# Splitting the k and v projection at token 1024 instead of token 640, with other PSUM banks for the first projection segments

### What is the reference?

```python
h = rms_norm(x, attn_norm_w)
q, k, v, gate_b, gate_c, u = split(h @ w_in)          # 2048 -> 1024, 256, 256, 1024, 1024, 1024
attn = banded_attention(q, k, v, sink_logits)          # |t-s| <= 128, 8 query heads, 2 kv heads
conv = gate_b * dwconv3(gate_c * u, mix_conv_w, mix_conv_b)
x = x + concat(rms_norm(attn), rms_norm(conv)) @ w_out
h = rms_norm(x, ffn_norm_w)
g = dwconv3(h @ w_gate, ffn_conv_w, ffn_conv_b)        # 2048 -> 5632
x = x + (silu(g) * (h @ w_up)) @ w_down
return rms_norm(x, final_norm_w)
```

### What was edited?

The two parts become tokens 0 to 1023 and 1024 to 1281. In the first part k takes four banks with 512 columns each and v the other four with eight groups; in the second k takes banks 0 and 1 with 258 columns and v banks 4 and 5 with three groups. The last group of v has only two real tokens; its 128-wide window would reach past the end of a chunk, so chunk 14 of it is now done behind chunk 15's two-column matmul. The first segments go to banks 2, 3, 0, 1 in this order, instead of 0, 1, 2, 3, and the first two wait only for the evictions of the first part's k. The ring of x buffers has 8 buffers of 1024 columns instead of 12 of 642, and the waits of the loads of w_kv and of the first two weight blocks of the segments stand at other pieces.

```diff
@@ -41,7 +41,7 @@
 assert R1BC + 5136 <= MIXT
 KRAW = SQ
 assert KRAW + 10256 <= R1BC
-NXB = 12
+NXB = 8
 WBUF = REST
 R2 = REST + 32768
 UBUF = R2
...
@@ -77,10 +77,10 @@
 SM_ONESF = 2160
 
 
-SEGX = [(0, 640), (640, 642)]
-KP = [0, 320, 640, 961]
-KN = [320, 320, 321, 321]
-VT = [[0, 1, 2, 3, 4], [5, 6, 7, 8, 9, 10]]
+SEGX = [(0, 1024), (1024, 258)]
+KP = [[0, 512], [1024]]
+KN = [512, 258]
+VT = [[0, 1, 2, 3, 4, 5, 6, 7], [8, 9, 10]]
 W_BLOCKS = [128 * hh for hh in range(8)]
 for _g in range(8):
     W_BLOCKS += [3584 + 128 * _g, 2560 + 128 * _g, 1536 + 128 * _g]
...
@@ -357,7 +357,7 @@
     def load_win(i):
         sl = i % 8
         if i < 6:
-            e.wait_ge(s.sq1, 30 if i == 4 else 32)
+            e.wait_ge(s.sq1, 20 if i == 4 else 28)
         elif i < 12:
             e.wait_ge(s.v_mm, 2)
         else:
@@ -389,8 +389,8 @@
         e.dma_start(out=m.wdb[b].rearrange("p a b -> p (a b)"), in_=dt["w_down"][k]).then_inc(s.d_wd[b], 16)
 
     for q in range(8):
-        if q >= 2:
-            e.wait_ge(s.sq1, 2 * q - 3)
+        if q >= 3:
+            e.wait_ge(s.sq1, 2 * q - 5)
         e.dma_start(out=m.wkv[:, 2 * q:2 * q + 2, :].rearrange("p a b -> p (a b)"), in_=dt["w_kv"][q]).then_inc(s.d_wk[q], 16)
     e.dma_start(out=m.ident, in_=dt["ident"][:, :]).then_inc(s.d_id, 16)
     e.dma_start(out=m.kmask[0:1, :], in_=dt["kmask"][:, :]).then_inc(s.d_km, 16)
@@ -446,25 +446,28 @@
         x_piece(16 * sg + kc)
         if sg == 0 and kc % 2 == 0:
             e.wait_ge(s.d_wk[kc // 2], 16)
+        if sg == 1 and kc == 0:
+            e.wait_ge(s.kraw, 1)
         for g in range(2):
-            if sg == 1 and kc == 0:
-                e.wait_ge(s.kraw, g + 1)
-            for h in range(2):
-                c0, n = KP[2 * sg + h], KN[2 * sg + h]
-                bk = 2 * g + h
+            for h, c0 in enumerate(KP[sg]):
+                n = KN[sg]
+                bk = 2 * g + h if sg == 0 else g
                 ins = e.matmul(ps[:, bk * 512:bk * 512 + n], lhsT=m.wkv[:, kc, 128 * g:128 * g + 128], rhs=m.h1T[:, kc, c0:c0 + n],
                                start=(kc == 0), stop=(kc == 15))
         if kc == 15:
             ins.then_inc(s.k_mm, 1)
-        order = (0, 1, 2, 3, 4, 5) if kc < 15 else (1, 0, 3, 2, 5, 4)
-        for jj in order if sg == 1 else [q for q in order if q < 5]:
+        if sg == 1 and kc == 0:
+            e.wait_ge(s.vout, 1)
+        nv = len(VT[sg])
+        for jj in range(nv):
+            if kc == 15 and jj ^ 1 < nv:
+                jj = jj ^ 1
             j = VT[sg][jj]
-            if sg == 1 and kc == 0 and jj in (0, 4):
-                e.wait_ge(s.vout, 1 if jj == 0 else 2)
-            nk = 2 if j == 10 and kc == 15 else 128
             c0 = 4 * 512 + 256 * jj
-            ins = e.matmul(ps[0:nk, c0:c0 + 256], lhsT=m.h1flat[:, kc * EXT + 128 * j:kc * EXT + 128 * j + nk],
-                           rhs=m.wkv[:, kc, 256:512], start=(kc == 0 and jj % 2 == 0), stop=(kc == 15 and jj % 2 == 0))
+            for kv, nk in [(kc, 128)] if j < 10 or kc < 14 else [(15, 2), (14, 128)] if kc == 15 else []:
+                ins = e.matmul(ps[0:nk, c0:c0 + 256], lhsT=m.h1flat[:, kv * EXT + 128 * j:kv * EXT + 128 * j + nk],
+                               rhs=m.wkv[:, kv, 256:512], start=(kv == 0 and jj % 2 == 0),
+                               stop=(kc == 15 and jj % 2 == 0 and nk == 128))
         if kc == 15:
             ins.then_inc(s.v_mm, 1)
 
@@ -479,11 +482,11 @@
     def seg(x):
         b, k = x // 3, x % 3
         c0, n = seg_cols(b, k)
-        bk = x % 4
+        bk = (x + 2) % 4
         if k == 0:
             e.wait_ge(s.d_wb[(b + 4) % 8], 16 * slot_count(b + 4))
         if x < 4:
-            e.wait_ge(s.kraw, 3 if x < 2 else 4)
+            e.wait_ge(s.kraw, max(2, x + 1))
         else:
             e.wait_ge(s.seg_ev, x - 3)
         for kc in range(16):
@@ -726,11 +729,13 @@
 
     def k_out(sg):
         e.wait_ge(s.k_mm, sg + 1)
-        n = KN[2 * sg]
-        c0 = KP[2 * sg]
         for g in range(2):
-            src = ps[:, 2 * g * 512:(2 * g + 2) * 512].rearrange("p (a b) -> p a b", a=2, b=512)[:, :, 0:n]
-            e.activation(out=m.kraw[:, g, c0:c0 + 2 * n].rearrange("p (a b) -> p a b", a=2, b=n), in_=src, func=AF.Copy).then_inc(s.kraw, 1)
+            if sg == 0:
+                src = ps[:, 2 * g * 512:(2 * g + 2) * 512]
+            else:
+                src = ps[:, g * 512:g * 512 + KN[1]]
+            c0, n = SEGX[sg]
+            e.activation(out=m.kraw[:, g, c0:c0 + n], in_=src, func=AF.Copy).then_inc(s.kraw, 1)
 
     def x_scales():
         e.wait_ge(s.st1_mm, 1)
@@ -880,15 +885,18 @@
 
     def v_out(sg):
         e.wait_ge(s.v_mm, sg + 1)
-        j0, nj = VT[sg][0], len(VT[sg])
-        e.tensor_copy(out=m.vtok[:, j0:j0 + 4, :].rearrange("p a b -> p (a b)"), in_=ps[:, 4 * 512:6 * 512]).then_inc(s.vout, 1)
-        e.tensor_copy(out=m.vtok[:, j0 + 4:j0 + nj, :].rearrange("p a b -> p (a b)"),
-                      in_=ps[:, 6 * 512:6 * 512 + 256 * (nj - 4)]).then_inc(s.vout, 1)
+        if sg == 0:
+            e.tensor_copy(out=m.vtok[:, 0:4, :].rearrange("p a b -> p (a b)"), in_=ps[:, 4 * 512:6 * 512]).then_inc(s.vout, 1)
+            e.tensor_copy(out=m.vtok[:, 4:8, :].rearrange("p a b -> p (a b)"), in_=ps[:, 6 * 512:8 * 512]).then_inc(s.vout, 1)
+        else:
+            e.tensor_copy(out=m.vtok[:, 8:10, :].rearrange("p a b -> p (a b)"), in_=ps[:, 4 * 512:5 * 512]).then_inc(s.vout, 1)
+            e.tensor_copy(out=m.vtok[0:2, 10, :], in_=ps[0:2, 5 * 512:5 * 512 + 256]).then_inc(s.vout, 1)
 
     def seg_out(x):
         b, k = x // 3, x % 3
         c0, n = seg_cols(b, k)
-        src = ps[:, (x % 4) * 512:(x % 4) * 512 + n]
+        bk = (x + 2) % 4
+        src = ps[:, bk * 512:bk * 512 + n]
         e.wait_ge(s.seg_mm, x + 1)
         if b < 8:
             if x == 0:
...
```

More of the change, by code:

```diff
@@ L61 @@
 LN1 = SQX
-assert SQX + 3 * 2568 <= JUNK
+assert SQX + 3 * 4096 <= BIAST
 ACT0 = MIXT
@@ L168, in __init__ @@
         self.kraw = cv(KRAW, [2, EXT], F32)
-        self.xb = [cv(MIXT + 2568 * i, [642], F32) for i in range(NXB)]
+        self.xb = [cv(MIXT + 4096 * i, [1024], F32) for i in range(NXB)]
         self.mixT = cv(MIXT, [16, NQ], BF16)
@@ L184, in __init__ @@
         self.acc1 = cv(ACC1, [1408], F32)
-        self.sqx = [cv(SQX + 2568 * i, [642], F32) for i in range(3)]
+        self.sqx = [cv(SQX + 4096 * i, [1024], F32) for i in range(3)]
         self.ln1 = cv(LN1, [1284], F32)
@@ L303, in build_program @@
     dt = {}
-    dt["xA"] = nc.dram_tensor("xA", [16, 128, 640], F32, kind="ExternalInput").ap()
-    dt["xB"] = nc.dram_tensor("xB", [16, 128, 642], F32, kind="ExternalInput").ap()
+    dt["xA"] = nc.dram_tensor("xA", [16, 128, 1024], F32, kind="ExternalInput").ap()
+    dt["xB"] = nc.dram_tensor("xB", [16, 128, 258], F32, kind="ExternalInput").ap()
     dt["w_kv"] = nc.dram_tensor("w_kv", [8, 128, 1024], F32, kind="ExternalInput").ap()
@@ L1165 @@
         m = dict(shared)
-        m.update({"xA": np.ascontiguousarray(xeT[:, :, 0:640]), "xB": np.ascontiguousarray(xeT[:, :, 640:EXT]), "xT": xT,
+        m.update({"xA": np.ascontiguousarray(xeT[:, :, 0:1024]), "xB": np.ascontiguousarray(xeT[:, :, 1024:EXT]), "xT": xT,
                   "kmask": kmask, "hflag": hflag})
```

### Where does the old version spend its time?

The page is one execution under the profiler, slowest core; times in us unless marked ns, Lnnn a source line. Parts: engine busy times, 40 slices in busy tenths (PEclk is TensorE's granted clock), DMA queues, the critical chain, the costliest instruction groups (busy, mean ns, idle before and its releaser), DMA issues.

```text
span 1421.6 us, 22027 instructions; the slowest of 8 cores (1419.0 to 1421.6 us)
## 1 busy us (share of the span) xinstructions
PE 1382.5 (97%) x8580; PEld 805.3 (57%) x8580; DVE 672.7 (47%) x1014; ACT 315.3 (22%) x573; POOL 119.3 (8%) x195
## 2 busy tenths in 40 slices
PE   5999999999999999999999999999999999999995
PEld 3666666666666655554455554445555445555475
DVE  4656777766533344433234444224344323444366
ACT  4613444442333311110001111001111001111231
POOL 1100000000010000000000000000000000100232
PEclk9999999999999999999999999999999999999997
DMA  9793332323964554444435443426444343940024
GB/s 222 193 149 58 61 54 53 60 52 68 242 139 80 95 92 74 75 74 71 73 65 101 77 76 59 81 42 115 75 75 75 70 78 65 166 89 16 0 84 155
DMA packets 34501, 126.15 MB, mean 89 GB/s; under 512 B 3936, under 2 KB 4064, under 8 KB 32352
## 3 DMA queue, kind: packets, MB, share of 16 engines
q0 software_dynamic: 23360, 97.30, 40.5%
q1 hardware_dynamic: 11040, 27.44, 5.8%
HBM read 213.63 MB, written 8.39 MB: 156 GB/s over the span
## 4 chain that ended last, share of the span: by engine, by line
PE 90%; DVE 4%; issue 2%; DMA 2%; ACT 1%; SPq 0%; POOL 0%; DVEq 0%; ACTq 0%; POOLq 0%
PE ps L614 22%; PE ps L634 21%; PE ps L654 16%; PE ps L490 14%; PE ps L550 8%; PE ps L689 3%; DVE arena L1062 1%; DMA arena<-xA 1%; PE ps L466 1%; PE ps L538 1%; PE ps L525 1%; PE ps L455 1%; DMA arena<-w_kv 1%; PE ps L511 1%; PE ps L509 1%
## 5 line engine op out<-in xcount | busy, mean ns | idle before, releaser
L614 PE MATMUL ps<-arena 128*128 128x342 bf16 x2112 | 317.3, 308 | 0.0
L634 PE MATMUL ps<-arena 128*128 128x512 bf16 x1408 | 315.5, 380 | 0.0
L614 PEld LDWEIGHTS ps<-arena 128*128 128x128 bf16 x2112 | 205.9, 97 | 110.5
L490 PE MATMUL ps<-arena 128*128 128x342 bf16 (+1 forms) x1536 | 237.0, 309 | 0.1
L634 PEld LDWEIGHTS ps<-arena 128*128 128x128 bf16 x1408 | 137.9, 98 | 164.4 <-issue 0.2
L654 PE MATMUL ps<-arena 128*128 128x512 bf16 x1056 | 228.4, 379 | 0.0
L832 ACT ACTIVATE arena<-arena 128x1024 f32<-128x1024 f32 x44 | 54.6, 1241 | 607.4 <-DVE arena L1034 607.4
L490 PEld LDWEIGHTS ps<-arena 128*128 128x128 bf16 x1536 | 145.6, 97 | 68.1 <-issue 0.4
L654 PEld LDWEIGHTS ps<-arena 128*128 128x128 bf16 x1056 | 103.3, 98 | 124.6
L1034 DVE TENSOR_TENSOR arena<-ps,arena 128x1026 f32<-128x1026 f32 x44 | 54.0, 1227 | 207.8 <-PE ps L614 207.6
L1057 DVE TENSOR_TENSOR arena<-ps,arena 128x512 f32<-128x512 f32 x96 | 66.4, 692 | 156.8 <-PE ps L654 156.6
(11 more groups left out here) (92 smaller groups left out, 917.6 us busy)
## 6 DMA issues: line engine op xcount, KB each, us to landing
arena<-w_gate POOLq DMA_DIRECT2D x44, 512.0 KB, 6.1
arena<-w_up POOLq DMA_DIRECT2D x44, 512.0 KB, 6.2
arena<-w_down POOLq DMA_DIRECT2D x16, 1408.0 KB, 12.5
arena<-w_in POOLq DMA_DIRECT2D x32, 512.0 KB, 6.2
arena<-xT SPq DMA_DIRECT2D x16, 513.0 KB, 20.0
arena<-w_out POOLq DMA_DIRECT2D x16, 512.0 KB, 6.6
arena<-xB SPq DMA_DIRECT2D x16, 321.0 KB, 15.0
arena<-xA SPq DMA_DIRECT2D x16, 320.0 KB, 15.4
```

Of the source, the lines that this page charges most:

```text
L490: ins = e.matmul(ps[:, bk * 512:bk * 512 + n], lhsT=m.wob[:, (b + 4) % 8, kc, :], rhs=m.h1T[:, kc, c0:c0 + n], start=(kc == 0), stop=(kc = ...
L614: ins = e.matmul(ps[:, (GATE_BANK + k) * 512:(GATE_BANK + k) * 512 + SEG], lhsT=m.gub[:, sl, kc, :], rhs=m.h2T[:, kc, SEG * k:SEG * (k + 1 ...
L634: ins = e.matmul(ps[:, off:off + w], lhsT=m.gub[:, sl, kc, :], rhs=m.h2T[:, kc, cc:cc + w], start=(kc == 0), stop=(kc == 15))
```

### What were the times without the change?

| | |
|---|---|
| median of 3 runs (range) | 1426.9 us (1425.11 to 1427.76) |
| the profiled execution | 1422.69 us |
| its span, slowest of 8 cores (all: 1419.0 to 1421.6) | 1421.6 us |
| TensorE matmuls busy | 1382.5 us (97%) |
| VectorE busy | 672.7 us (47%) |
| ScalarE busy | 315.3 us (22%) |
| GpSimd busy | 119.3 us (8%) |
| mean DMA rate over the span | 89 GB/s |

### Faster or slower?

The edit hardly moved the run time (+0.37%).

| | before | after |
|---|---|---|
| median | 1426.5 us | 1431.5 us |
| ratio of after to before | | 1.0037, 95% interval 1.0021 to 1.0053 |
| span of the profiled execution, slowest core | 1421.6 us | 1430.7 us |
| mean over the 8 cores in the profile: second part begins | 40.6 us | 51.2 us |
| the same: first segment begins | 61.2 us (60.2 to 62.0) | 68.4 us (64.9 to 71.1) |

The change made the kernel slower by 0.37%, 5 us. The profiled execution of the kernel before was a quick one (1422.7 us against a median of 1426.5), so the two profiles lie 9 us apart, more than the medians do. From the first segment to the end the cores need 1358.9 us before and 1359.4 us after, in the mean: what was lost was lost ahead of the segments.

A forecast was written before the change was run, and what follows sets the result against it. Bound by loads first, then TensorE: first part to 49 to 50 us, plus 1.3, 8.8 and 1 to 1.5 us, segments at 60.5 to 61.5 instead of 61.7 us, gain 0.5 to 1 us; forecast 1426.0 us, range 1422.0 to 1430.5.

The forecast's parts named there:

- the second part: Tokens 1024 to 1281: sixteen chunks at 0.55 us, 8.8 us, plus 1.3 us for evictions and 1 to 1.5 us lag.
- the lag of ScalarE and VectorE: In the second part: about 1.0 us for two short pieces, behind by their evictions, another 1 to 1.5 us.
- Total bytes were the same: Loads of the first part: same total bytes, so its last piece lands at about 44.7 us, 2.1 MB still to come.
- the end of the first part: Last long piece lands about 44.7 us; its square and copy, then a last chunk of 1.8 us: 49 to 50 us.
- The strongest way to slower: Waits at the parts' border halve the clock for half the second part: 4.5 us, 1430.5 us; slower by over 0.2%: 0.22.
- The border's waits: Between the parts: evictions of k and v stand before the second part, whose v waits for one: 1.3 us.
- TensorE's work: Matmuls of both parts: hardly changed, 37 us against 17 + 19 us before.
- square and copy of a long piece: First part, pieces of 1024 columns: scale from 0.74 and 0.81 us to 1.15 and 1.3 us.
- everything behind the first segment: From the segments on: everything behind them keeps its pace.
- the segments' new banks: At the segments: their new banks wait less, but they waited for next to nothing before.

### Why was the prediction wrong?

**The main cause.** It was forecast 1426.0 us with no change to speak of, range 1422.0 to 1430.5; measured were 1431.5 us, slower by 0.37%. The cause is the new order of the loads. The ring of x buffers went from 12 to 8, so on every core seven of the 16 short pieces of the second part (tokens 1024 to 1281, 129 KB a piece) were issued only when that part had begun, the first of them at 51.4 to 54.1 us. The load of the first segment weights waits for a count of ScalarE's squares of x pieces; the change moved it from the 30th square to the 20th, and so it was issued at 52.5 to 55.2 us, among them. On the slowest core the short pieces then took a median of 7.6 us from issue to landing. TensorE waited for x 4.7 us in the mean of the cores, and on every core its clock fell to half for some us at that stall. With the last eight short pieces in buffers of their own, so that all were issued by 51.0 to 52.5 us, and everything else of the change kept, the kernel took 1426.2 us, ratio 0.9995 (0.9985 to 1.0004) to the kernel before: the whole loss was gone.

**It takes both: late pieces and the weight load.** With the weight load at the 16th square, into the stretch in which the DMA engines had been idle, the ratio was 1.0013 (1.0004 to 1.0023): about two thirds of the loss came back with one number changed. With it at the 30th square the short pieces landed in 4.0 us instead of 7.6, but the first segment then waited 1.6 to 4.6 us for its weights, in one run of 1434.8 us. How the two meet is in the changed kernel's queues on the slowest core. The short pieces go through SyncE's queue (q1), the weights through GpSimd's (q0); the columns are packets, MB and share of the 16 engines, from 58 to 60 us, from 60 to 62 and from 62 to 64:

```profile
q0 software_dynamic: 56, 0.23, 87.0%
q1 hardware_dynamic: 111, 0.10, 18.2%
```

```profile
q0 software_dynamic: 65, 0.26, 79.7%
q1 hardware_dynamic: 23, 0.02, 5.1%
```

```profile
q1 hardware_dynamic: 611, 0.54, 98.0%
q0 software_dynamic: 21, 0.03, 8.4%
```

While the weights moved, the short pieces nearly stood still, though four to six of them were on their way; when the weights were in, 0.54 MB of short pieces moved within 2 us. On core 5, from 58 to 60 us, no packet of them moved at all. So the two didn't share the engines evenly: the weight load went first. The Trainium skill, "DMA: Bandwidth & Descriptors", section "Queues, rings and completion order", says that an engine takes turns between the queues that it has work for, and drains a whole packet, typically 9 to 17 descriptors, before it switches. The trace agrees if the weight load is a single turn of each engine. It has 144 of the trace's packets, nine for an engine, and took 29.4% of the engines' time from 54 to 66 us, 3.5 us for each. That it is one turn is an inference; no run here shows the turns of an engine.

**The step that failed** is the second part: sixteen chunks at 0.55 us, 8.8 us, with 1.3 us for the evictions and 1 to 1.5 us for the lag of ScalarE and VectorE. That took the pieces as given. Total bytes were the same, the prediction said, and computed when the last long piece lands; it put the wait for the short ones at nothing, and never asked when the last of them may be issued or what the moved weight load would meet. The diff showed both: a ring of 8 in which the 9th short piece waits for the first one's square, and a weight load gated by the 20th. The second part took 17.3 us (51.2 to 68.4 in the mean of the cores). With the pieces in their own buffers it took 11.3 us, and 11.7 us from the end of the first part to the first segment, about as the forecast had it (11.5 us).

**The term that was a little off: the end of the first part.** 49 to 50 us were forecast; the second part began at 51.2 us in the mean. The forecast had the last long piece land at 44.7 us and one chunk follow it. On the slowest core ScalarE got that piece at 46.6 us, and three chunks were still to begin: a piece had come late, at 39.3 us, TensorE waited 3.4 us for it and did much of the first two chunks behind it at a low clock (four k matmuls 1.64 us instead of 0.87), and the pieces that followed came about as fast as it could work, 1.75 us for a chunk. In the mean that makes 1 to 2 us, and it is in the versions without the loss too (their second part began at 50.7 us). What the moved gates of the w_kv loads do here wasn't tried by itself.

**The strongest way to slower that was named** was a clock drop at the border of the parts, worth 4.5 us. The border's waits came about as forecast: 1.1 us for the evictions (1.3 forecast) and 0.5 us for x behind them. In the changed kernel's profile the clock was 1.00 all through them, on every core (50 to 55 us). It dropped later, at the waits for x; on the slowest core, with waits of 3.3 and 1.5 us, it was 0.52 from 65 to 70 us and the last five chunks took 4.9 us instead of 2.75. There the drop added about 2 us to a stall that the loads made. The drop at the border is real, though: with the last eight short pieces in their own buffers it came on two of the eight cores (granted 0.80 from 50 to 55 us and 0.85 from 55 to 60 us on core 3), whose second part took 12.3 us where most of the others took 10.9. So it costs about 1.4 us on some cores, and that version still showed no loss.

**What was right.** TensorE's work stayed (1382.5 and 1383.7 us busy), square and copy of a long piece took 1.06 and 1.13 us, everything behind the first segment kept its pace (1358.9 and 1359.4 us), and the split itself is neutral: with the late pieces mended and the weight load at the 16th square the ratio was 0.9997 (0.9987 to 1.0006). That the segments' new banks gain nothing wasn't tried by itself; the timelines show the first segment right behind the last v matmul both before and after.

### What carries over to other kernels?

When a diff changes a ring's depth or a load's gate, write down for every late load which event lets it be issued and what else is issued then; equal total bytes say nothing of that. A stretch with idle DMA engines (share 0.21 here, from 50 to 55 us) just ahead of one in which the loads hold up TensorE is a sign of a ring that is too short; here the small pieces could have memory that is used only later. A big load for the next stage, started early to be in time, should go into the idle stretch or behind the last piece that the present stage waits for: a small load that is wanted at once may otherwise get next to nothing until the big one is in.

### What did the runs show of the hardware?

Besides the meeting of the two queues above: single issue instructions for short xB pieces took much longer than the rest. SyncE's issue of one took 0.33 us as a rule, but one took 2.91 us on the slowest core, where the last seven issues took from 54.1 to 62.3 us. With the weight load at the 30th square, out of that stretch, the longest on the same core was 1.47 us. The lines give the time of an issue in ns (shortest, median, longest) and the first and last start, with the load at the 20th square and at the 30th:

```profile
L341 SPq DMA_DIRECT2D arena<-xB x7: 327/331/2907, 54.1 to 61.5; - x7
```

```profile
L341 SPq DMA_DIRECT2D arena<-xB x6: 327/328/1473, 53.5 to 56.3; - x6
```

That the weight load lengthens an issue isn't shown by this: the longest of these issues on each core was 0.54 to 2.91 us with the weight load in that stretch and 0.40 to 1.64 us with it later. Nor did it make the loss: cores 5 and 6, whose longest issues were 0.86 and 1.26 us, waited for x as long as the slowest core (5.5 and 5.9 us against 5.3).
